# Cumulative decay sums of a chunked delta rule: from TensorE products to a broadcast transfer and a GpSimd mask addition

**Profiler page.** How to read it: one execution, slowest core, us unless ns; L and a number is a source line. 1 busy time by engine, 2 the same in 40 slices (tenths; PEclk the granted TensorE clock), 3 DMA queues, 4 the chain that set the end, 5 groups by cost and what they waited for, 6 DMA issues and landing times. The chain is left out here.

```text
span 2864.9 us, 37486 instructions
## 1 busy us (share of the span) xinstructions
PE 2698.2 (94%) x15153; PEld 1821.4 (64%) x15153; DVE 943.1 (33%) x2004; ACT 557.3 (19%) x1309; POOL 395.1 (14%) x438
## 2 busy tenths in 40 slices
PE   6999999999899999999999889999997599999993
PEld 3555677667667777777777778888754344444441
DVE  4444344334334453344445241221123311111113
ACT  2122122212132232223222231111000011111110
POOL 3111211121221221112112100000000000000002
PEclk9999999999999999999999599999999699999997
DMA  6112211312101110111011356640211599999995
GB/s 242 38 37 81 87 45 53 92 53 78 49 5 27 32 32 1 32 32 31 1 32 32 121 180 213 215 151 23 89 68 36 221 421 423 421 424 413 411 408 210
DMA packets 162502, 398.08 MB, mean 139 GB/s; under 512 B 11579, under 2 KB 102971, under 8 KB 150019
## 3 DMA queue, kind: packets, MB, share of 16 engines
q1 hardware_dynamic: 147842, 361.14, 33.9%
q0 software_dynamic: 6176, 21.83, 2.0%
q10 hardware_dynamic: 8336, 13.03, 1.2%
HBM read 323.02 MB, written 73.14 MB: 138 GB/s over the span
## 5 line engine op out<-in xcount | busy, mean ns | idle before, releaser
L483 PE MATMUL at_p<-ring,hT 128*128 128x512 f32 x1152 | 539.2, 615 | 1.1 <-PEq L2846 1.1
L1064 PE MATMUL dn_p<-hT,ring 128*128 128x344 f32 x1536 | 476.0, 454 | 0.0
L483 PEld LDWEIGHTS at_p<-ring,hT 128*128 128x128 f32 x1152 | 304.1, 274 | 167.3 <-issue 90.8
L1064 PEld LDWEIGHTS dn_p<-hT,ring 128*128 128x128 f32 x1536 | 277.7, 190 | 116.5
L2015 PE MATMUL mx_prod<-hT,ring 128*128 128x256 f32 (+1 forms) x1024 | 232.8, 381 | 3.0 <-PEq L2846 3.0
L2015 PEld LDWEIGHTS mx_prod<-hT,ring 128*128 128x128 f32 x1024 | 194.4, 190 | 31.2 <-issue 3.1
L2015 PE MATMUL mx_prod<-oBT,ring 128*128 128x256 f32 (+1 forms) x512 | 118.2, 385 | 3.7 <-DMA ring<-in_w_out_b 3.7
L1677 POOL TENSOR_SCALAR ring<-ring,conv_w 128x1024 f32<-128x1024 f32 x24 | 68.3, 2847 | 364.2 <-ACT ring L1309 364.2
L2688 PE MATMUL ex_ps_g<-ring,ex_xT 128*128 128x512 f32 x256 | 115.0, 602 | 0.0
L2715 PE MATMUL ex_y_ps<-ring,ex_hidT 128*128 128x512 f32 x256 | 114.1, 599 | 0.0
L2701 PE MATMUL ex_ps_l<-ring,ex_xT 128*64 128x512 f32 x512 | 113.4, 595 | 0.0
(11 more groups left out here) (463 smaller groups left out, 3438.4 us busy)
## 6 DMA issues: line engine op xcount, KB each, us to landing
ring<-in_w_e_gate SPq DMA_DIRECT2D x32, 2048.0 KB, 13.6
ring<-in_w_e_up SPq DMA_DIRECT2D x32, 2048.0 KB, 15.6
ring<-in_w_e_down SPq DMA_DIRECT2D x32, 2048.0 KB, 17.3
y_scratch<-tails SPq DMA_DIRECT2D x16, 2048.0 KB, 8.4
ring<-in_w_in SPq DMA_DIRECT2D x13, 2048.0 KB, 14.4
ring<-in_w_in SPq DMA_DIRECT2D x32, 512.0 KB, 7.0
mx_w_a<-in_w_out_a SPq DMA_DIRECT2D x32, 256.0 KB, 2.7
y_scratch<-ex_y ACTq DMA_DIRECT2D x16, 512.0 KB, 11.3
```

The costliest lines, as they stand in the source:

```text
L483: mm = nc.tensor.matmul(bank, perm_tokens(m.hT, g, t, k), weights[:, k, :], start=(k == 0), stop=(k == KD - 1))
L1064: mm = nc.tensor.matmul(bankp[j][:, 0:C3], weights[:, k, WPOS[part], :], m.hT[:, k, j * C3:(j + 1) * C3], start=(k == 0), stop=(k == KD - 1))
```

**Old kernel.**

| | before |
|---|---|
| median of 3 runs | 2873.71 us (2873.58 to 2875.46) |
| profiled execution | 2866.65 us, its span 2864.9 us |
| TensorE busy (products) | 2698.2 us, 94% of the span |
| VectorE busy | 943.1 us, 33% |
| ScalarE busy | 557.3 us, 19% |
| GpSimd busy | 395.1 us, 14% |

**Task.**

```python
gc = jnp.cumsum(g, axis=2)                      # within each chunk, per head
gch = jnp.moveaxis(gc, 3, 2)
decay = jnp.exp(jnp.where(causal, gch[..., :, None] - gch[..., None, :], -jnp.inf))
kb = k * beta[..., None]
lower = jnp.where(strict, jnp.einsum('bnihd,bnjhd->bnhij', kb, k) * decay, 0.0)
tmat = jax.lax.linalg.triangular_solve(lower + eye, ...)
...
a_intra = jnp.einsum('bnihd,bnjhd->bnhij', q, k) * decay
...
def step(S, xc):                                # the recurrence over the chunks
    v_new = u_i - jnp.einsum('bihk,bhkv->bihv', w_i, S)
    o_i = jnp.einsum('bihk,bhkv->bihv', qd_i, S) + jnp.einsum('bhij,bjhv->bihv', a_i, v_new)
    S = S * gt_i[..., None, None] + jnp.einsum('bihk,bihv->bhkv', kd_i, v_new)
```

**Modification.** The cumulative sums of all heads and chunks are computed once, turned, so that each (chunk, head) is a row of 128 sums. VectorE copies the 64 rows to SBUF, SyncE stores them to a scratch tensor in DRAM, and for each head a transfer reads its eight rows onto all 128 partitions, straight into `decay`. For head h + 1 it is issued after the first chunk of head h's recurrence. GpSimd then adds the causal mask in place, between the first taps of k and of q, and ScalarE exponentiates in place in the same slots 13 and 14. TensorE's `decay_sums` goes away, and the items per head are 102.

```diff
-        ITEMS = 96 + 2 + 2 + 2 + 2
+        ITEMS = 96 + 2 + 2 + 2
...
+                def spread_sums(h):
+                    if h:
+                        sp.wait_ge(S["S_ready"], NC * (h - 1) + 1)
+                    sp.dma_start(decay, m.gc_scr[:, h:h + 1, :].rearrange("c o k -> o c k").to_broadcast([P, NC, P])
+                                 ).then_inc(S["sums_landed"], 16)
+
+                sp.wait_ge(S["sums_kept"], 1)
+                sp.dma_start(m.gc_scr.rearrange("c h k -> (c h) k"), X[0:64, :]).then_inc(S["sums_stored"], 16)
+                sp.wait_ge(S["sums_stored"], 16)
+                spread_sums(0)
                 for h in range(DNH):
                     if h + 2 < DNH:
                         load_chunk(sp, m, m.plan.index(("dn", h)) + 2)
...
                     if h >= 1:
                         sp.wait_ge(S["S_ready"], NC * h)
                         sp.dma_start(m.p_S[h - 1], S_[:, (h - 1) % 2, :]).then_inc(S_stored[(h - 1) % 2], 16)
+                    if h + 1 < DNH:
+                        spread_sums(h + 1)
...
                     nc.tensor.matmul(x[1][:, 0, 0:64], m.triu, g, start=True, stop=True)
+                    nc.tensor.matmul(x[1][0:64, 1, :], g, m.triu, start=True, stop=True)
                     nc.tensor.matmul(x[2][:, 0, 0:64], m.ones, g, start=True, stop=True).then_inc(S["gc_done"], 1)
...
-                def decay_sums(h):
-
-                    for u in range(2):
-                        nc.tensor.matmul(x[u], m.ident_b, bcast(m.mask_decay.unsqueeze(1), [P, 4, P]),
-                                         start=True, stop=False, skip_group_check=True)
-                        for c in range(4):
-                            mm = nc.tensor.matmul(x[u][:, c, :], bcast(m.g_all[:, 4 * u + c, h:h + 1], [P, P]), m.triu,
-                                                  start=False, stop=True, skip_group_check=True)
-                        mm.then_inc(S["R_done"], 1)
-                        yield
...
-                    yield from decay_sums(h)
...
                     act.wait_ge(S["gates_ready"], 1)
-                    act.wait_ge(S["R_done"], 2 * h + u + 1)
-                    if h:
-                        act.wait_ge(S["aT_ready"], 2 * h)
+                    act.wait_ge(S["sums_masked"], h + 1)
                     for c in range(4 * u, 4 * u + 4):
-                        nc.scalar.activation(decay[:, c, :], x[u][:, c % 4, :], ACT.Exp,
+                        nc.scalar.activation(decay[:, c, :], decay[:, c, :], ACT.Exp,
                                              bias=neg_gc[:, c, h:h + 1]).then_inc(S["decay_ready"], 1)
...
                 dve.wait_ge(S["gc_done"], 1)
...
+                nc.vector.tensor_copy(X[0:64], x[1][0:64, 1, :]).then_inc(S["sums_kept"], 1)
...
+                def mask_sums(h):
+
+                    pool.wait_ge(S["sums_landed"], 16 * (h + 1))
+                    nc.gpsimd.tensor_tensor(decay, decay, bcast(m.mask_decay.unsqueeze(1), [P, NC, P]), ALU.add
+                                            ).then_inc(S["sums_masked"], 1)
+
...
                         tap0(g, "k")
+                        mask_sums(g)
                         tap0(g, "q")
                         root(g)
                         masked(g, 0)
...
+    m.gc_scr = nc.dram_tensor("gc_scratch", [NT, DNH, P], F32, kind="Internal").ap()
```

More of the change, by code:

```diff
@@ L965, in stage_deltanet @@
                        "evac_act ssq_done ssq_kept weight_ready root_ready tap0 conv_done silu_done squared "
-                       "R_done decay_ready KK_done U_ready QK_done kv_turned kv_ready "
+                       "decay_ready KK_done U_ready QK_done kv_turned kv_ready "
                        "aT_ready turned_T Tt_ready T_ready Us_ready M_done M_copied TMt_done blocks_ready "
@@ L970, in stage_deltanet @@
                        "tails_kept pool_step raw_zero tapped S_zero ba_zero ba_kept ba_turned rows_landed conv_turned "
-                       "conv_ready")
+                       "conv_ready sums_kept sums_stored sums_landed sums_masked")
         S_stored = [semaphore(nc, m, f"dn_S_stored{i}") for i in range(2)]
```

**Forecast.** The prediction took TensorE to bound the kernel through the delta rule's recurrence. A gain of 18.4 us, less 0.2 for an added product and 1.5 for waiting, gave about 17 us off 2873.7: 2857 us, range 2852 to 2864 us.

**Effect.** About level: a run takes 0.28% less time than it did.

The kernel became faster, by about half of what was forecast. The median went from 2873.15 us (2868.72 to 2876.24, ten runs) to 2864.19 us (2858.91 to 2870.31, ten runs): a ratio of 0.9972, with a 95% interval of 0.9964 to 0.9981, that is 5.5 to 10.3 us less. The forecast was about 17 us less, 2857 us with a range of 2852 to 2864 us.

The account below looks back on a forecast made before the run.

Parts of the forecast that it names:

- TensorE sets the pace here: In the delta rule's recurrence TensorE is busy 99.55 of 100 us, so work taken off it there comes off the time.
- Seven heads at 2.12 us: In steady heads the removed decay sums held TensorE from 1110.69 to 1112.81, so each of seven gains 2.12 us.
- Head 0 gives 3.54 us: In head 0, where TensorE runs slower, the removed decay sums held it from 820.66 to 824.20, a gain of 3.54 us.
- An extra product of 0.2 us: On TensorE one product of the same kind as those removed is added once, costing about 0.2 us.
- The replacement (a transfer onto all partitions and GpSimd's mask addition) fits beside the path: Outside head 0, a transfer landing in 6.7 us and a GpSimd mask addition of about 2.9 us both fit.
- Head 0 waits 1 to 2 us for its sums: In head 0 the sums are stored, then spread and masked, without the lead of other heads; 1 to 2 us of waiting.
- The way to the slow side, by late sums: Late spreads hold TensorE 3 us in each head: a loss of about 7 us, 2881 us; chance of slower 0.05.

**Why the prediction was right in its direction and wrong in its size.**

**The main cause.** In each of the seven steady heads (a recurrence beside the preparation of the next head) the change takes 2.12 us off TensorE, as forecast. But it also moves one projection product (0.58 us) out from in front of the head's second square sums, nine one-column products that write to a PSUM bank from which VectorE still has to read the second half of the key products. TensorE now comes to them before VectorE has freed the bank. Its weight loads wait there for 0.84 us a head, and not for 0.26 us, and in three of the seven heads of the trace the granted clock fell to 0.50 about a microsecond behind these sums. With this one operation of VectorE a slot earlier in the changed kernel, and nothing else altered, the wait for VectorE and the falls in the steady heads disappear: the kernel takes 2856.29 us, inside the forecast range of 2852 to 2864 us, and its ratio to the kernel before is 0.9932 and no longer 0.9972. With the square sums four products later it takes 2853.42 us, a ratio of 0.9927.

- *TensorE sets the pace here, so what is taken off it comes off the time, as long as nothing makes it wait.* Right, with its condition: the shortest head takes 97.62 us before and 95.49 us with the wait removed, 2.1 us less, the time that the sums held TensorE. The condition was checked for the replacement alone.
- *Seven heads at 2.12 us.* This is the step that failed: it took the removed work as the difference and did not ask what the new dealing of 102 items over 24 slots does to the places where TensorE meets the other engines. The seven heads gained 7.98 us in the trace and not 14.8 us (687.89 us before, 679.91 us after). With the wait removed they take 671.03 us, another 8.9 us less: 7 x 0.56 = 3.9 us for the wait (96.06 against 95.50 us in an undisturbed head), and about 5.0 us for three falls of the clock, 1.7 us each. Head by head the changed kernel is 2.11 to 2.24 us slower than that run in the three heads with a fall and 0.56 to 0.72 us in the four others. The forecast had neither term. The seven heads then gain 16.9 us, 2.0 us more than forecast, and most of these 2.0 us have nothing to do with the sums: in the kernel before TensorE's products also stood idle for 2.9 us late in three heads, waiting for no engine, and in that run for 1.2 us; the forecast had nothing for this either.
- *Head 0 gives 3.54 us.* Too high. Its sums took so long because they fell into a stretch in which the granted clock was low: the mean from 820 to 830 us was 0.83 before. The fall there came behind an idle time of 0.63 us and that head's first square sums. After the change it comes behind them as well, the mean from 820 to 830 us is again 0.83, and the slow microseconds are spent on projections. Up to the first recurrence (from the same gate addition on) the pass took 91.4 us before and 89.5 us after, 1.9 us less. Here the fall of the clock did not go away with the work under which it lay. That the forecast's net for head 0, 3.54 - 0.2 - 1.5 = 1.8 us, comes out so near is luck: its gain was too high by about as much as the wait, which did not come (below).
- *An extra product of 0.2 us.* It held TensorE for 0.37 us, from 808.27 to 808.64 us, once; too small to matter.
- *The replacement (a transfer onto all partitions and GpSimd's mask addition) fits beside the path.* Right. The transfer lands after 8.0 us (forecast 6.7 from a load of the same size), the mask takes 2.0 us (forecast 2.9), and nobody waits for it. With TensorE's sums put back and the replacement kept, the kernel takes 2875.17 us, a ratio of 1.0003 (0.9993 to 1.0013) to the kernel before.
- *Head 0 waits 1 to 2 us for its sums.* It did not: the store of the sums landed after 1.8 us (the forecast had taken 6.7 us for it too), GpSimd began the mask at 819.9 us, and ScalarE's exponentials at 823.5 us waited for nothing.
- *The way to the slow side, by late sums.* It did not occur; the late party was VectorE, at a place that the forecast did not look at. Its price of about 7 us was loose too: 3 us in each of seven heads against a gain of 2.12 us is 6.2 us.

That it is the wait and not the place of the one-column products was tested from both sides. In the changed kernel with the second square sums two products earlier the products' wait grew by about 1.2 us, the clock fell in all seven steady heads, and the time rose to 2879.64 us (a ratio of 1.0018). In the kernel before, with VectorE's operation delayed so that the weight loads' wait grew by 1.3 us, the clock fell in four of seven heads and the time rose to 2893.23 us (1.0055), while moving the sums later there, where the products had no wait, left it at 2874.01 us (0.9997).

In the steady heads of these runs the falls at the second square sums come behind idle times of TensorE's products of 0.29 to 1.45 us, with nine products of one column right after the idle time. That these small products matter is not shown: no run has the wait with other products behind it, and the two falls seen near the end of a head, behind 1.67 and 1.97 us of idle time, have none near them. A fall lasts about 3.4 us in the changed kernel: from 937 us, when the weight loads begin to come 0.57 us apart, to about 940.4 us. The Trainium skill, "TensorE: Matmul & The Clock Gate", section "A second HAM failure mode: psum-queue depth-cycling", describes a kernel in which short idle times between groups of products made the clock go back and forth. The traces here agree with that, with an idle time of 0.29 us once in a head of 96 us. The same page of the Trainium skill, section "Terms", puts the price of a slow stretch at its length times one minus the ratio: for three falls of about 3.4 us this gives an estimate of 5.1 us, and the traces have about 5.0 us.

What stays open is why the clock fell in three heads of the seven and not in the four others, which had the same wait of 0.84 us; the three lie 290 us apart, every third head, but nothing seen in TensorE's instructions ahead of them tells them from the others. The falls were counted in one profiled execution of each kernel; how many the other executions had is not on record.

**What to carry to other kernels.**

When work is taken off the engine that sets the pace, list every place where that engine waits for another and count again how much of its own work stands ahead of each: a gap of 0.26 us that cost nothing became 0.84 us because one product was dealt to another slot. Behind such a wait look at the granted clock in fine windows (a few us); over 100 us a fall of 3.4 us shows only as 0.98 (860 to 960 us after the change). Look in the trace before the change too: a fall behind a wait stood in head 0 there. A wait that another engine causes can be as easily removed on that engine: one slot number in VectorE's list brought the ratio to the kernel before from 0.9972 to 0.9932, and 8.9 us in the seven heads of the traces.

**What the runs showed of the hardware.**

- Behind an idle time of 0.29 us of the products (0.84 us of the weight loads) and 2 us of one-column products the granted clock fell from 1.00 to 0.50 (2.4 to 1.2 GHz) for about 3.4 us, in three heads of seven. With 1.03 to 1.20 us of idle time it fell in four of seven, with 1.45 us in seven of seven, and with 0.26 us of the weight loads and none of the products, as in the kernel before, in none of seven.
- A fall of about 3.4 us cost about 1.7 us: a head of 98.9 us, less 96.06 us and 1.2 us of wait. In the kernel before with VectorE's operation delayed, two falls twice as long cost 3.5 us each, and two short ones 1.7 and 1.9 us after other idle times of 1.75 and 1.62 us in the same heads are taken off.
- On GpSimd, adding a bf16 mask to 1024 f32 columns took 2.0 us, less than the 2.92 us of two multiplications of 512 f32 columns.
- A transfer that spreads eight rows of 512 bytes over 128 partitions landed in 8.0 us, where a weight load of the same 512 KB landed in 6.6 us, with no effect on the time.
